# Separate dependency keys for the two transfers that fill a K, diagonal K or q tile

## What was changed

Each of the three rings' tiles gets two keys in place of one (`planes=2`: two keys that both cover the tile's bytes and don't overlap each other), and each of the two transfers into a tile writes one of them. Readers still list both. The q and diagonal tiles are declared with 68 partitions in place of 80.

```diff
-    kring = [B(f"kr{i}", [128, CH], BF16) for i in range(NKV)]
+    kring = [B(f"kr{i}", [128, CH], BF16, planes=2) for i in range(NKV)]
-    qring = [B(f"qr{i}", [80, CH], BF16) for i in range(NQ)]
+    qring = [B(f"qr{i}", [68, CH], BF16, planes=2) for i in range(NQ)]
-    kdring = [B(f"kd{i}", [80, CH], BF16) for i in range(NQ)]
+    kdring = [B(f"kd{i}", [68, CH], BF16, planes=2) for i in range(NQ)]
...
-                    ld("sp", r, r[0:64, :], q_s[j, d, h // 2, :], reads=[("q_s", j)])
-                    ld("sp", r, r[67:68, :], c_s[j, 3:4, :, h, :], reads=[("c_s", j)], sem=r.name + "c")
+                    ld("sp", r, r[0:64, :], q_s[j, d, h // 2, :], reads=[("q_s", j)], keys=r.keys[0:1])
+                    ld("sp", r, r[67:68, :], c_s[j, 3:4, :, h, :], reads=[("c_s", j)], sem=r.name + "c", keys=r.keys[1:2])
                     ld("sp", w, w[64:128, :], q_s[j, d, h // 2, :], reads=[("q_s", j)])
-                    ld("sp", kd, kd[0:64, :].rearrange("p (a t) -> p a t", a=2), k_s[j, d, h // 2, :, 256:512], reads=[("k_s", j)])
-                    ld("sp", kd, kd[64:67, :].rearrange("p (b t) -> p b t", b=4), c_s[j, 0:3, :, h, :], reads=[("c_s", j)], sem=kd.name + "c")
+                    ld("sp", kd, kd[0:64, :].rearrange("p (a t) -> p a t", a=2), k_s[j, d, h // 2, :, 256:512], reads=[("k_s", j)], keys=kd.keys[0:1])
+                    ld("sp", kd, kd[64:67, :].rearrange("p (b t) -> p b t", b=4), c_s[j, 0:3, :, h, :], reads=[("c_s", j)], sem=kd.name + "c", keys=kd.keys[1:2])
...
-                        ld("sp", kr, kr[64 * a:64 * a + 64, 0:n], k_s[u, d, h // 2, a, 0:n], reads=[("k_s", u)], sem=(kr.name, a))
+                        ld("sp", kr, kr[64 * a:64 * a + 64, 0:n], k_s[u, d, h // 2, a, 0:n], reads=[("k_s", u)], sem=(kr.name, a), keys=kr.keys[a:a + 1])
```

## The program it belongs to

```python
def forgetting_attention(q, k, v, log_f):
    # q, k, v: (B, H, S, Dh); log_f: (B, H, S) float32
    c = jnp.cumsum(log_f, axis=-1)            # inclusive cumulative log-forget (B,H,S)
    def one_block(i):
        ...
        logits = jnp.einsum("bhqd,bhkd->bhqk", qb, k,
                            preferred_element_type=jnp.float32) * scale
        logits = logits + cb[..., :, None] - c[..., None, :]
        causal = kpos[None, :] <= qpos[:, None]
        logits = jnp.where(causal, logits, -jnp.inf)
        p = jax.nn.softmax(logits, axis=-1).astype(v.dtype)
        return jnp.einsum("bhqk,bhkd->bhqd", p, v)
...
    mix = jnp.concatenate([conv_out, attn_out], axis=-1) @ w_out[l]
    x = x + rmsnorm(mix, g_mix_post[l])
    h = rmsnorm(x, g_ffn_pre[l])
    y = (jax.nn.silu(h @ w_gate[l]) * (h @ w_up[l])) @ w_down[l]
    x = x + rmsnorm(y, g_ffn_post[l])
```

## Where the time went without the edit

| | before |
|---|---|
| time, median of 3 runs | 2863.05 us (2854.21 to 2874.22) |
| profiled execution's own time | 2874.26 us |
| span of the profiled core | 2871.7 us (the eight: 2837.5 to 2871.7) |
| PE busy | 2356.3 us, 82% |
| ACT busy | 1578.2 us, 55% |
| DVE busy | 1066.8 us, 37% |
| mean granted TensorE clock, eight cores | 0.915 to 0.922 |
| chain that ended last, by engine | DMA 40%; PE 35%; SPq 11%; issue 5%; ACT 4%; DVE 4% |
| its largest lines | PE pbig L372 35%; DMA s_kr<-k_s 23%; SPq L344 9%; DMA s_qr<-q_s 9%; DMA s_kd<-k_s 6% |
| K load, issue to landing, median | 3.0 us |

### Its profile

The page is one execution under the profiler, slowest core; times in us unless marked ns, Lnnn a source line. Parts: engine busy times, 40 slices in busy tenths (PEclk is TensorE's granted clock), DMA queues, the critical chain, the costliest instruction groups (busy, mean ns, idle before and its releaser), DMA issues.

```text
span 2871.7 us, 53550 instructions; the slowest of 8 cores (2837.5 to 2871.7 us)
## 1 busy us (share of the span) xinstructions
PE 2356.3 (82%) x19680; PEld 1068.8 (37%) x19680; DVE 1066.8 (37%) x1645; ACT 1578.2 (55%) x1393; POOL 539.9 (19%) x901
## 2 busy tenths in 40 slices
PE   6856768688788867787779979988987988998996
PEld 2322333333333423343334434434433433444442
DVE  3523344344343443324324413332432342442553
ACT  2234555566566455565557747665765765774221
POOL 0221121121212222023103202301301310310401
PEclk9978899899989987998989999999999998999998
DMA  5734545455644665455443444444445345454453
GB/s 134 174 94 115 127 108 136 119 122 156 151 98 122 150 141 128 127 134 128 144 153 107 138 156 131 128 138 149 127 142 157 107 133 160 121 160 157 125 160 97
DMA packets 225325, 384.27 MB, mean 134 GB/s; under 512 B 34736, under 2 KB 152752, under 8 KB 222896
## 3 DMA queue, kind: packets, MB, share of 16 engines
q1 hardware_dynamic: 191840, 296.52, 34.6%
q0 software_dynamic: 33232, 84.34, 14.3%
HBM read 350.19 MB, written 72.55 MB: 147 GB/s over the span
## 4 chain that ended last, share of the span: by engine, by line
DMA 40%; PE 35%; SPq 11%; issue 5%; ACT 4%; DVE 4%; POOL 1%; DVEq 0%; ACTq 0%; POOLq 0%
PE pbig L372 35%; DMA s_kr<-k_s 23%; SPq L344 9%; DMA s_qr<-q_s 9%; DMA s_kd<-k_s 6%; ACT s_pt L1076 2%; DVE s_tmp L860 1%; SPq L347 1%; DMA s_cv<-conv_s 1%; DVE s_x L862 1%; ACT L384 0%; DMA s_xs<-xT 0%; DVE s_hT L465 0%; ACT s_rstd L384 0%; DMA wd_b<-w_down 0%
## 5 line engine op out<-in xcount | busy, mean ns | idle before, releaser
L1076 ACT ACTIVATE s_pt<-pbig,s_bias 128x2048 bf16<-128x2048 f32 x512 | 1006.1, 1965 | 716.8 <-PE pbig L372 711.1
L372 PE MATMUL pbig<-s_h,s_wr 128*128 128x512 bf16 x2816 | 714.2, 391 | 18.2 <-DVE s_sa L908 17.5
L372 PE MATMUL pbig<-s_qr,s_kr 64*128 64x512 bf16 x1024 | 324.3, 397 | 287.3 <-DMA s_kr<-k_s 221.4
L372 PEld LDWEIGHTS pbig<-s_vr,s_pt 128*128 128x128 bf16 x8832 | 358.5, 100 | 173.6 <-issue 62.8
L372 PE MATMUL pbig<-s_vr,s_pt 128*128 128x65 bf16 x8832 | 379.6, 197 | 17.3 <-DVE s_atok L1116 8.5
L372 PEld LDWEIGHTS pbig<-s_h,s_wr 128*128 128x128 bf16 x2816 | 248.7, 100 | 355.3 <-issue 142.6
L908 DVE SCALAR_TENSOR_TENSOR s_sa<-s_th,pbig 128x512 f32<-128x512 f32 x176 | 120.7, 686 | 560.1 <-ACT s_th L907 549.4
L372 PE MATMUL pbig<-s_qw,s_kr 64*128 64x512 bf16 x1024 | 325.9, 400 | 2.7 <-DMA s_qw<-q_s 2.7
L1085 POOL TENSOR_SCALAR_AFFINE_SELECT s_pt<-s_pt 128x128 bf16<-128x128 bf16 x256 | 84.0, 328 | 1144.0 <-ACT s_pt L1081 1118.6
L372 PE MATMUL pbig<-s_actA,s_wr 128*128 128x512 bf16 x1024 | 260.9, 386 | 1.5 <-DVE s_mix L941 1.1
L409 POOL TENSOR_TENSOR s_ssA<-s_ssA,s_sqr 128x512 f32<-128x512 f32 x112 | 154.1, 1376 | 556.4 <-ACT s_sqr L402 552.0
(11 more groups left out here) (142 smaller groups left out, 2297.8 us busy)
## 6 DMA issues: line engine op xcount, KB each, us to landing
s_wr<-wg_b SPq DMA_DIRECT2D x88, 512.0 KB, 4.4
s_wr<-wu_b SPq DMA_DIRECT2D x88, 512.0 KB, 5.2
s_wr<-wd_b SPq DMA_DIRECT2D x128, 352.0 KB, 3.6
s_vr<-v_s SPq DMA_DIRECT2D x288, 130.0 KB, 2.9
s_kr<-k_s SPq DMA_DIRECT2D x448, 64.0 KB, 3.1
s_xs<-xT POOLq DMA_DIRECT2D x48, 512.0 KB, 6.6
s_u<-u_s POOLq DMA_DIRECT2D x32, 540.0 KB, 9.5
s_x<-xT POOLq DMA_DIRECT2D x32, 512.0 KB, 5.7
```

Of the source, the lines that this page charges most:

```text
L372: P.op("pe", lambda e: e.matmul(out, lhsT=lhsT, rhs=rhs, start=start, stop=stop, **kw), reads=reads, writes=[wkey])
L1076: P.op("act", lambda e: e.activation(out=p[:], in_=pbig[:, 0:4, :], func=AF.Exp, bias=bias[:, c, h:h + 1], scale=1.0), reads=bk + bias.key ...
```

## On the chip

New time over old: 0.882, so faster.

The changed kernel takes 2527.34 us (median) against 2858.63 us: the ratio is 0.882, with a 95% interval of 0.877 to 0.887.

What follows compares the result with a forecast made beforehand. The prediction took TensorE, busy 82% of the span, to set the end, with most of SyncE's queue time hidden. 190 us of waits and 30 us of clock, 220 us from 2863, gave 2640 us, 8 times in 10 between 2560 and 2750.

Steps and rivals of the forecast that it cites:

- The halts go, and the queue then waits at ring slots instead, at no cost: SyncE's queue in attention: 1494 us of halts at second transfers go; the 189.9 us wait for ring slots may grow.
- The way to a slower kernel that was named: Queue halts at ring slots, earlier transfers crowd weight loads, TensorE's 240 us return plus some 30: 2895 us; slower, chance 0.03.
- The ceiling of TensorE's waits: TensorE in attention: 221.4 us of waits for late K tiles and 18.4 us for q tiles, 240 us together.
- 80% of these waits: Of TensorE's 240 us at K and q tiles, 190 us come back; the rest becomes waits for exponentials or ring slots.
- The clock was to give 30 us: TensorE from 400 to 1600 us: half the 0.89 to 0.96 clock gap over 962 us of work, estimated 30 us.
- most of the queue's time hidden: SyncE's queue: most of its time does not show in the span, as TensorE, busy 82%, sets the end.
- the 20% held back: The part of TensorE's 240 us at K and q tiles expected to turn into waits for exponentials or ring slots.
- the forecast 220 us: Whole kernel: the total gain, 190 us of TensorE waits at K and q tiles together with 30 us from the clock.

## Review

### Why the prediction was right in its direction and too small

The main cause: SyncE's in-order queue was full for nearly all of the attention stretch, because it stopped 1494 us for the first transfer of a tile to land before issuing the second; from 150 to 2620 us it waited only 34.9 us for a slot to be freed. Giving the two transfers keys of their own took these stops out, and TensorE's idle time fell from 515.4 to 239.0 us and its busy time from 2356.3 to 2282.3 us. The forecast had this mechanism right. What failed are two sizes in its sum: TensorE's waits that could come back were counted at K and q tiles alone, and too little was given to the clock.

**The halts go, and the queue then waits at ring slots instead, at no cost: right.** The queue's waits for matmuls to free a slot rose from 189.9 to 1013.0 us, and TensorE's wait for K fell from 221.4 to 8.3 us all the same. The way to a slower kernel that was named, weight loads crowded by earlier transfers, did not come: the three kinds of weight load landed in 3.2 to 4.4 us in the median, against 3.6 to 5.2 us before. The Trainium skill, Perfetto Trace Analysis, section DMA Instruction — HWDGE (DVE, Sync), places the semaphore wait of such a DMA in the issuing sequencer, ahead of its start. The trace agrees: the waits are instructions of SyncE ahead of the DMA, and in the 1053.0 us for which SyncE stood at K tiles it issued nothing from behind.

**The ceiling of TensorE's waits was taken as K and q alone, 240 us: this step failed first.** The list of TensorE's waits in the kernel before had two more for work on the same queue, 35.3 us for the load of the convolution output and 25.2 us for a store of the gated values; they fell to nothing and to 6.4 us, 54 us more. A full queue delays all that stands in it. With only the q and diagonal K tiles changed, the kernel took 2634.9 us and 222 us came back, although TensorE's own waits for those tiles were only some 24 us, and its wait for the unchanged K tiles fell from 221.4 to 49.3 us.

**80% of these waits were to come back, the rest to turn into other waits: too careful.** TensorE's idle time fell by 276 us, not 190. The waits for K, q and the two others fell by 279 us together (213 + 12 + 54); the only growth of note was 12 us at the exponentials.

**The clock was to give 30 us and gave 74 us.** The same matmuls in the same order were busy 74 us less, with the granted clock at 0.967 in the mean of the cores instead of 0.919. Half of the gap between a stretch with stalls (0.89) and one with few (0.96) was taken, over two fifths of the work, and priced at 30 us; worked out again, these figures give some 35 us. In fact the clock rose in the whole attention stretch, to 1.00 from 1200 to 2000 us in the changed kernel. In seven kernels with the same matmuls the clock went up and the busy time down in step with the idle time (515, 420, 419, 320, 295, 243, 239 us idle; 2356, 2331, 2331, 2303, 2297, 2286, 2282 us busy). No run held the clock fixed, so that the shorter stalls raise the clock is read from this row of kernels. The granted clock is a mean over stretches at the full 2.4 GHz and at 1.2 GHz; the profiled core stood at the lower one 61 times, 450 us in all, in the kernel before, and 27 times, 177 us, in the changed one. The Trainium skill, TensorE: Matmul & The Clock Gate, section Loop structure matters more than you think, says that a long wait for a DMA between matmuls drops the clock. These kernels agree: as TensorE's wait for K fell from 221.4 to 8.3 us, the mean clock rose from 0.919 to 0.967.

**That the tile's own latency might be the cause was not weighed, and it is not.** With both transfers issued together but the queue made to wait behind them, the kernel took 2755.04 us, though a K tile was complete 3.7 us behind its first issue instead of 6.2 us. With the second half of K issued one step later and no wait at all a tile was complete only after 11.3 us, and the kernel took 2532.73 us, the gain kept. And in the kernel before, the V load moved between the two K transfers brought 2752.06 us, though K still landed half by half. What counts is that the queue stands, not the time in which one tile fills.

**The reading of the chain was there and not used.** DMA and the queue's issuing held 51% of the chain that ended last, which says that the queue, not only TensorE, set the end. The forecast called most of the queue's time hidden and summed the waits seen at TensorE; the time it left out (54 us of other waits, 44 us of clock, and most of the 20% held back) is the 130 us between the forecast 220 us and the 350 us between the spans.

### What to carry to other kernels

An in-order DMA queue that waits for a landing stops everything behind it. Add up its halts at landings and its issue times over a stretch. If these alone fill the stretch, so that the queue hardly ever waits for a slot to be freed (34.9 of 2470 us here before the change, 858.0 of 2130 us after it), all consumers of that queue are late, and a little room gives back more than the waits charged to the one tile. And when a dependency is tracked by tile, two transfers that write different parts of it need keys of their own, or other issues placed between them.

### What the runs showed that was not expected

With the halts gone, K loads took longer to land, 3.9 us in the median against 3.0 us, and the longest 18.1 us against 10.5 us. More transfers are in flight at once (DMA share 0.61 against 0.52 from 400 to 1600 us), which would explain it, though no run shows that this is the reason. TensorE's wait for K was still only 8.3 us.
